# Inverse roots of the mix and attention norms: square root and reciprocal replaced by exp(-ln/2) and a Newton step

### What does this kernel compute?

```python
def rms_norm(x, g):
    return x * lax.rsqrt(jnp.mean(x * x, axis=-1, keepdims=True) + EPS) * g

h = rms_norm(x, g_mix_norm)
z = h @ w_in                               # q, k, v of three branches, gates, zu, zv
o_attn = g0 * o_cmp + g1 * o_sel + g2 * o_win     # three attentions, masked softmax
o_mix = gelu(zu) * (tril(sp_w) @ rms_norm(gelu(zv)) + sp_b)
o = concatenate([rms_norm(o_attn, g_out[:512]), rms_norm(o_mix, g_out[512:])])
x = x + o @ w_out
h = rms_norm(x, g_ffn_norm)
x = x + square(relu(h @ w_ff1)) @ w_ff2
```

### Which lines change?

At the four places named above `norm_root` becomes `root_guess` on ScalarE (a logarithm of the mean square, then the exponential of minus half of it), and `norm_inv` becomes `root_exact` on VectorE (one Newton step, five small operations, each of which waits for the one before). The norms of the input rows keep the old pair.

```diff
+        near_sb = sb("near_sb", [P, 2, NT])
+        n_log, n_newton = sem("n_log"), sem("n_newton")
...
+            def root_guess(kind, t, n=1):
+                guesses[0] += 1
+                act.wait_ge(n_ssq, NORM[kind, t + n - 1] + 1)
+                act.activation(stat(rstd, kind, t, n), stat(ssq, kind, t, n), ACT.Ln, bias=eps_sb[:, :],
+                               scale=1.0 / norm_width(kind)).then_inc(n_log, 1)
+                act.wait_ge(n_log, guesses[0])
+                act.activation(stat(rstd, kind, t, n), stat(rstd, kind, t, n), ACT.Exp, scale=-0.5).then_inc(n_root, 1)
...
-            norm_root("mix", 0, NT)
+            root_guess("mix", 0, NT)
...
                 if s == 35:
-                    norm_root("attn", 0, 2)
+                    root_guess("attn", 0, 2)
                 if s == 51:
-                    norm_root("attn", 2)
+                    root_guess("attn", 2)
...
-            norm_root("attn", 3)
+            root_guess("attn", 3)
...
+            def guess_link(ins):
+                newton[0] += 1
+                ins.then_inc(n_newton, 1)
+                dve.wait_ge(n_newton, newton[0])
+
+            def root_exact(kind, t, n=1):
+                roots[0] += 1
+                y, v, a = stat(rstd, kind, t, n), near_sb[:, 0, 0:n], near_sb[:, 1, 0:n]
+                dve.wait_ge(n_ssq, NORM[kind, t + n - 1] + 1)
+                guess_link(dve.tensor_scalar(v, stat(ssq, kind, t, n), 1.0 / norm_width(kind), EPS, ALU.mult, ALU.add))
+                dve.wait_ge(n_root, roots[0])
+                guess_link(dve.tensor_tensor(a, y, y, ALU.mult))
+                guess_link(dve.tensor_tensor(a, a, v, ALU.mult))
+                guess_link(dve.tensor_scalar(a, a, -0.5, 1.5, ALU.mult, ALU.add))
+                dve.tensor_tensor(y, y, a, ALU.mult).then_inc(n_rstd, 1)
...
-            norm_inv("mix", 0, NT)
+            root_exact("mix", 0, NT)
             lo(21)
...
                 if s == 36:
-                    norm_inv("attn", 0, 2)
+                    root_exact("attn", 0, 2)
                 if s == 52:
-                    norm_inv("attn", 2)
+                    root_exact("attn", 2)
...
-            norm_inv("attn", 3)
+            root_exact("attn", 3)
```

More of the change, by code:

```diff
@@ L672, in norm_sum @@
                                ).then_inc(n_ssq, 1)
+            guesses = [0]
+            def root_guess(kind, t, n=1):
[5 more added lines that the diff above has]
+                act.activation(stat(rstd, kind, t, n), stat(rstd, kind, t, n), ACT.Exp, scale=-0.5).then_inc(n_root, 1)
             def norm_root(kind, t, n=1):
@@ L1110, in norm_inv @@
                 dve.reciprocal(stat(rstd, kind, t, n), stat(rstd, kind, t, n)).then_inc(n_rstd, 1)
+            newton = [0]
+            def guess_link(ins):
[12 more added lines that the diff above has]
+                dve.tensor_tensor(y, y, a, ALU.mult).then_inc(n_rstd, 1)
             def ffn_rows(t, i):
```

### What did one profiled run look like?

One profiled execution on the slowest core, in us unless ns is written; L12 is line 12 of the kernel. 1 busy time (PEld: TensorE's weight loads), 2 busy tenths in 40 slices (PEclk: granted clock), 3 DMA queues, 4 the chain that ended last, 5 costly groups with the idle time before them and its releaser, 6 DMA issues.

```text
span 603.3 us, 8925 instructions
## 1 busy us (share of the span) xinstructions
PE 591.7 (98%) x3009; PEld 494.1 (82%) x3009; DVE 390.0 (65%) x653; ACT 299.9 (50%) x533; POOL 94.8 (16%) x150
## 2 busy tenths in 40 slices
PE   8999999999999999999999999999999999999997
PEld 7777777888898889988888888888888888888885
DVE  3799862686688577656445434454368777788766
ACT  6865543638465667544323332233246555565561
POOL 1550000122222232222222122220000000000000
PEclk9999999999999999999999999999999999999999
DMA  8934247387878677777888888884326566555563
GB/s 308 325 94 140 93 160 252 108 290 186 240 147 226 141 148 211 116 181 170 246 222 205 262 199 230 216 201 122 105 92 200 197 185 197 174 153 179 193 207 139
DMA packets 33596, 112.51 MB, mean 186 GB/s; under 512 B 4560, under 2 KB 4848, under 8 KB 30752
## 3 DMA queue, kind: packets, MB, share of 16 engines
q1 hardware_dynamic: 28176, 72.56, 36.5%
q0 software_dynamic: 5248, 39.58, 28.7%
q10 hardware_dynamic: 144, 0.00, 0.0%
HBM read 110.03 MB, written 39.85 MB: 248 GB/s over the span
## 4 chain that ended last, share of the span: by engine, by line
PE 84%; DVE 6%; DMA 3%; issue 2%; POOL 2%; ACT 2%; SPq 1%; ACTq 0%; DVEq 0%
PE ps L356 23%; PE ps L358 23%; PE ps L357 23%; PE ps L1953 4%; PE ps L1941 2%; DMA xT<-in_xt 1%; PE ps L1903 1%; PE ps L1812 1%; PE ps L1904 1%; DMA pe_sb<-in_cmp_pe 1%; POOL rope_k L519 1%; PE ps L1669 1%; DVE ht_lo L1123 1%; PE ps L1775 1%; PE ps L1884 1%
## 5 line engine op out<-in xcount | busy, mean ns | idle before, releaser
L356 PE MATMUL ps<-ht_hi,w_hi_sb 128*128 128x512 f32 (+1 forms) x280 | 107.7, 385 | 0.0
L358 PE MATMUL ps<-ht_hi,w_lo_sb 128*128 128x512 f32 (+1 forms) x280 | 107.3, 383 | 0.0
L357 PE MATMUL ps<-ht_lo,w_hi_sb 128*128 128x512 f32 (+1 forms) x280 | 107.3, 383 | 0.0
L1030 ACT ACTIVATE w_hi_sb<-raw 128x1024 fp32r<-128x1024 f32 (+1 forms) x64 | 61.1, 954 | 61.1 <-PE ps L358 61.1
L1556 DVE TENSOR_TENSOR w_lo_sb<-raw,w_hi_sb 128x1024 fp32r<-128x1024 f32 (+1 forms) x64 | 68.5, 1089 | 32.5 <-ACT w_hi_sb L1030 32.3
L358 PE MATMUL ps<-w_hi_sb,a_lo 128*128 128x512 f32 x224 | 87.2, 389 | 0.0
L357 PE MATMUL ps<-w_lo_sb,a_hi 128*128 128x512 f32 x224 | 87.2, 389 | 0.0
L356 PE MATMUL ps<-w_hi_sb,a_hi 128*128 128x512 f32 x224 | 87.1, 389 | 0.0
L356 PE MATMUL ps<-w_hi_sb,ht_hi 128*128 128x512 f32 x192 | 81.6, 425 | 1.5 <-DVE w_lo_sb L1090 0.9
L1529 DVE TENSOR_TENSOR aq<-aq (+1 forms) x32 | 22.1, 692 | 86.3 <-ACT aq L1016 52.0
L358 PE MATMUL ps<-w_hi_sb,ht_lo 128*128 128x512 f32 x192 | 75.3, 392 | 0.0
(11 more groups left out here) (211 smaller groups left out, 922.3 us busy)
## 6 DMA issues: line engine op xcount, KB each, us to landing
raw<-in_w_ff SPq DMA_DIRECT2D x48, 512.0 KB, 4.3
forms<-in_w_ff POOLq DMA_DIRECT2D x32, 512.0 KB, 4.8
raw<-forms SPq DMA_DIRECT2D x32, 512.0 KB, 3.7
forms<-in_w_ff POOLq DMA_DIRECT2D x48, 256.0 KB, 4.8
raw<-in_w SPq DMA_DIRECT2D x23, 512.0 KB, 4.7
forms<-forms POOLq DMA_DIRECT2D x32, 256.0 KB, 5.0
xs<-in_x SPq DMA_DIRECT2D x8, 512.0 KB, 9.6
raw<-in_cmp_w SPq DMA_DIRECT2D x8, 512.0 KB, 4.5
```

The costliest lines, as they stand in the source:

```text
L356: pe.matmul(out, l_hi, r_hi, start=start, stop=False)
L357: pe.matmul(out, l_hi, r_lo, start=False, stop=False)
L358: return pe.matmul(out, l_lo, r_hi, start=False, stop=stop)
L1030: act.activation(w_hi_sb[:, FS[slot], 0:n], raw[:, slot, 0:n], ACT.Copy).then_inc(w_hi, 1)
```

### How fast was the old version?

| | |
|---|---|
| profiled execution | 605.03 us |
| its span on the core | 603.3 us |
| TensorE matmuls busy | 591.7 us (98%) |
| VectorE busy | 390.0 us (65%) |
| ScalarE busy | 299.9 us (50%) |
| GpSimd busy | 94.8 us (16%) |
| chain that ended last, by engine | PE 84%, DVE 6%, DMA 3%, issue 2%, POOL 2%, ACT 2% |

### What was predicted before the run?

TensorE, busy 98% of the span, was taken as the bound, so only its attention-stage waits could move the end. 605.3 - 1.2 (wait) - 0.2 (slack handed on) + 0.2 (mix norm) = 604.1 us, range 602.9 to 607.4.

### Faster or slower?

Change in run time: +0.58%.

The changed kernel takes 609.21 us (median of 6 runs, 607.80 to 610.03) against 605.40 us of the kernel before in the same comparison: a ratio of 1.0058, 95% interval 1.0048 to 1.0069. It is slower, by 3.8 us.

The account below looks back on a forecast made before the run.

Parts of the forecast that it names:

- The tables: At the four roots: logarithm and exponential share one table (chance 0.6), six or so of seven loads go, 1.21 us wait goes.
- The time, had the table been shared: Whole kernel: 605.3 less 1.2 for the wait, less 0.2 slack handed on, plus 0.2 at the mix norm: 604.1 us.
- The mix norm, in that case: Mix norm: inverse root ends 0.8 us later on VectorE, pushing the row maximum; 0 to 0.3 us is lost.
- The way to the other side: Each function loads its own table, VectorE's result about 2.1 us later, TensorE waits at three of four sites: 608 us; slower 0.31.
- The two places without a wait for the root: The other two attention-norm sites, tile 2 and tile 3: no TensorE wait there now, so they gain nothing.

Follow-up runs that it names:

- the two late ones: Profiled runs of two kernels: square root with reciprocal and Newton step on VectorE (605.98 us), and the changed kernel with three VectorE roots placed later (606.21 us).

### Why was the prediction wrong?

The prediction was 604.1 us, range 602.9 to 607.4, with faster as the likeliest side; the kernel took 609.21 us against 605.40.

The main cause: logarithm and exponential were not served by one table as the kernel was built. ScalarE loads one for each, at all four roots (mix norm, attention norm of tiles 0 and 1 together, of tile 2, of tile 3), and the second load (1.28 us) stands between the two functions. Together with the four linked Newton operations this gives VectorE its inverse root about 2.16 us later than before. VectorE works its list in order, so what stands behind the root is late as well: row maxima and low parts at the mix norm, row maxima and an addition to the residual at tile 2, at tile 3 the addition that uses the root. TensorE then waits for what is made from them. With both functions in one table and nothing else altered the kernel took 603.72 us against 605.68.

- **The tables: here it failed.** The step was that logarithm and exponential lie in one table, so that six or so of seven loads go and a wait of TensorE of 1.21 us with them. The prediction gave this a chance of 0.6 and took its likeliest time from it. No row of the profile before bore on it, since the kernel before has no logarithm. The trace after shows four loads at the logarithm and four at the exponential, eight where there were seven, and the wait is 1.31 us. The Trainium skill's page "ScalarE: Activation LUTs", section "Table sets: the hidden batching unit", counts one load for a logarithm followed by an exponential. The trace disagrees with that for the kernel as built; it agrees for the kernel that was told to load the shared set, where one load of 1283 ns serves all four roots and the softmax.
- **The time, had the table been shared: close, with two small errors.** Forecast were 604.1 us, 1.2 us saved; the kernel with the shared table took 603.72 us, 2.0 us less than the kernel before. In the profiled runs the four places gave back 1.50 us, and 0.23 us came from the stages ahead of the change, which is scatter. The wait of 1.21 us for the probabilities near 202 us went whole, as said, and that place gave back 1.40 us; a root costs ScalarE 0.44 us (198.76 to 199.20), where 0.6 was said.
- **The mix norm, in that case: the term was too high.** Forecast was a delay of VectorE's root of 0.8 us and a loss of 0 to 0.3 us, because the next exponential started 0.6 us after the row maximum was out. The delay was 0.88 us and the place gained 0.10 us. The 0.45 us that VectorE was idle ahead of that row maximum were left out; with them 1.03 us can be absorbed, more than the delay.
- **The way to the other side: right in the main.** The prediction named it: a load for each function, VectorE's result about 2.1 us later, its row maxima behind it, about 1 us of TensorE at three of four places. Measured are 2.16 to 2.17 us late, and 1.11, 0.74 and 0.82 us lost at the mix norm, tile 2 and tile 3, with 0.11 us at tiles 0 and 1, where TensorE was already waiting for ScalarE itself. Only at tile 3 no row maxima stand behind the root, as the softmax steps are over; the addition that uses it is late itself. What was mis-sized is the weight of this case: it had less than even odds, and the range ended at 607.4, below the 608 us that the case was priced at. A case with a chance of 0.4 belongs inside the range.
- **The two places without a wait for the root: right in its case, not a general rule.** It was said that tile 2 and tile 3 gain nothing with a shared table, and they gained nothing (0.00 us each). With two tables they lost 1.56 us together. A place without a wait isn't safe from a longer delay: it has a slack. At the mix norm the rows of the kernel before show it whole (0.45 us of idle time and a gap of 0.58 us, 1.03 us together, where the measured delays give 1.05 and 1.09), at tile 3 they show 0.64 of 1.35 us.

Neither half of the change costs much alone. With the logarithm and exponential but VectorE's old reciprocal the kernel took 606.07 us, with the square root and the Newton step 605.98 us, both against 605.68. At the mix norm, tile 2 and tile 3 the delays of VectorE's result were about 1.5 us and 0.8 to 1.0 us, each place absorbs 1.05 to 1.43 us, and only the sum of some 2.2 us goes well beyond it. That it is VectorE's stop, and not ScalarE's longer occupation, is shown by the kernel with all eight loads in which VectorE takes three of its roots later in its list: 606.21 us against 605.67. There the additions behind the mix norm's root come 0.10 us late instead of 1.11, and tile 2 adds 0.01 instead of 0.74, while tile 3, whose root was left in its place, still adds 0.82. ScalarE's own stop, 0.11 us longer, accounts for the 0.11 us at tiles 0 and 1.

Not settled: the profiled runs of the changed kernel lose 2.8 us, the medians 3.8 us in one comparison and 2.3 us in the other (607.93 against 605.67). The profiled run of the first was the fastest of its six. Two things differ between runs. One is the stages up to 139 us, which moved by -0.33 to +0.99 us between the profiled runs; the two late ones, with 0.86 and 0.99 us, have a longest wait of TensorE for VectorE's copy of the queries of 1.2 and 1.1 us, the others of 0.4 us. The other is the granted clock of TensorE: the five of the eleven runs of the changed kernel with 0.997 took 609.07 to 610.03 us, the six with 0.998 or more 607.45 to 609.67, and no run of the kernel before whose clock is on record was below 0.998. What made that wait longer and the clock lower was not looked into. Nor do the listed waits of TensorE make the whole 2.8 us: those for probabilities, low parts, additions and the rows made from them grew from 2.4 to 4.5 us.

### What carries over to other kernels?

Two functions of ScalarE that could share a table are not thereby loaded as one: look at the table loads in the trace of a small kernel that has both, or name the shared set, before pricing a change by it. A delay on an engine that works off the critical path was free here up to a slack and paid in full beyond it, so test two small delays together and not only one by one, and read the slack from the rows where they show it: the idle time ahead of the delayed work, and the gap until its consumer starts. Where a late result can't be avoided, let the engine that consumes it take it later in its list, behind the work that others wait for. This needs a later place: at tile 3 the next instruction uses the root.

### What was not expected of the hardware?

A switch of tables costs no more than the load itself. At the root of tiles 0 and 1 the exponential starts 1.60 us after the logarithm with the load between them (201.49 to 203.09), and 0.33 us after it in the kernel with one table (198.76 to 199.09): 1.27 us for a load of 1.28 us. Nor is there a gap ahead of a load: one begins at 200.19, 0.02 us after the instruction before it ended (199.97 + 0.20). The Trainium skill's page "ScalarE: Activation LUTs", section "What ACT_TABLE_LOAD costs", gives about 1283 ns for the load and about 1380 ns of drain beside it, 2.66 us for a switch; the load agrees with the trace (1283 ns), the drain does not show at these places, and the measurement decides.

The precision of the slack was the other surprise: at tile 3 delays of 1.53 and 2.17 us cost 0.18 and 0.82 us, which gives 1.35 us of slack both times.
